# Five of the 31 taps of a causal depthwise convolution taken from TensorE to VectorE, in a decoder trunk on eight cores

## The chip, the cores and the metric

The kernel runs on the eight cores of one Trainium2 chip. Each core works alone on its own part of the batch (one prompt sequence of 2048 positions and 16 of the 128 sample sequences, 4 positions each); there is no exchange between cores. The time is that of the slowest core, in microseconds (us), as the median of several executions. Engines are called as in the profile: PE (TensorE), DVE (VectorE), ACT (ScalarE), POOL (GpSimd), SP (SyncE). All data and weights come as float32 in HBM; matmuls run in bf16 with float32 sums.

## The reference

Four layers, each a half-step SwiGLU FFN, a token mixer, and another half-step FFN, all with RMSNorm before and after. The change is in the mixer of layer 0, a Conformer convolution module:

```python
def conformer_conv(x, buf, w_in, conv_w, conv_b, ln_g, ln_b, w_out):
    a = x @ w_in                                          # (B, L, 2D)
    glu = a[..., :D_MODEL] * jax.nn.sigmoid(a[..., D_MODEL:])
    ext = jnp.concatenate([buf.astype(glu.dtype), glu], axis=1)   # (B, 30+L, D)
    c = depthwise_conv(ext, conv_w) + conv_b              # width 31, one filter a channel
    c = jax.nn.silu(layernorm(c, ln_g, ln_b))
    return c @ w_out, ext[:, -(CONV_A_WIDTH - 1):]
...
def trunk(...):                                           # D_MODEL 1024, D_FF 2816
    for i in range(DEPTH):
        f = swiglu(rmsnorm(h, g[0]), ffn_w_in[i, 0], ffn_w_down[i, 0])
        h = h + FFN_HALF * rmsnorm(f, g[1])
        xm = rmsnorm(h, g[2])
        ... m = mixer(xm): conformer_conv, short_gated_conv, chunk_gmlp, multiscale_pool
        h = h + rmsnorm(m, g[3])
        f = swiglu(rmsnorm(h, g[4]), ffn_w_in[i, 1], ffn_w_down[i, 1])
        h = h + FFN_HALF * rmsnorm(f, g[5])
```

## The kernel before

**Tiles.** Activations lie with the channels on the partitions (8 groups `c` of 128 channels) and positions along the free axis. A core's 2048 prompt positions and 64 sample positions are six tiles: tiles 0 and 1 with 384 positions, tile 2 with 256 prompt and 64 sample positions, tiles 3 and 4 with 384, tile 5 with 256. Tiles 0 to 2 (the first group) run through all four layers side by side, one in each of three slots, then tiles 3 to 5 (the second group) do; a slot goes on to its second tile when its first is done. Below, "the first tile" of a group is that in slot 0, "the last" that in slot 2.

**Weights.** All weights are cut into blocks of 128x128 ("items"), in the order in which a tile uses them (`item_plan`). They stream from HBM through a ring of 9 slots with 16 items each, by DMAs that POOL issues; a slot is loaded again when all three tiles have used it. So no tile can be more than 144 items ahead of another. `LEAD` (104, 52, 0 items) is how far ahead the first and second tile are meant to be.

**Order.** `Sched` is a list scheduler in Python. Each tile is a strand: a generator of operations, kept in a first-in first-out queue per engine. Again and again the scheduler takes, among the heads of all queues, the one that can start first by its own cost table (`c_pe`, `c_act`, `c_dve`), and of those that can start at the same time the one whose strand is furthest behind (position in the item list less `LEAD`); operations marked `hot` (the norms before and after a mixer or FFN) go ahead of the rest. The order is then fixed, and each engine runs its list in that order.

**Mixer A** (`mixer_a`, the mixer of layer 0) has, per tile: `a_in` (16 items and one gated product for each of 8 channel groups, result in `glub`, bf16, at twice its value since the gate is tanh+1); the convolution; a LayerNorm; SiLU; `a_out` (64 items); the norm after the mixer, `postnorm`. The convolution of channel group `c` is 31 matmuls whose weights are diagonal 128x128 blocks ('diag' items) and whose moving operand is `glub` shifted by one position each, all summed in one PSUM bank. The last tile of the first group has its 64 sample positions as a second set of 31 matmuls into the same bank. ACT then reads the bank twice (`f` = half of it plus the bias in float32, `sq` = its square), and DVE makes the bf16 copy `xn` of `f`. When all 8 groups are done, `tok_sums` lets PE sum `xn` and `sq` over the channels (24 or 48 matmuls with one column), DVE and POOL (`pow`) make mean and scale of them, `bcast` (float32 matmuls with 128 or 64 columns) spreads them over the partitions, and four DVE instructions over half of the channels each (128x1536 elements in a tile of 384 positions) apply them to `f`; ACT's SiLU follows. `postnorm` has the same shape with `tok_sums` over the squares, one `bcast` and four such DVE instructions (f times scale, h plus f, for each half); `prenorm` squares `h` on ACT, in two halves, before its own `tok_sums`.

Of the kernel before, what the change touches and what calls it, by code (L numbers as in the profile page):

```python
# [31 lines left out]
BI = 16  # L32
NRING = 9
MAXG = 8
SHIFT_G = (0, 1)
SCAN_G = (2, 3)
ZPAD = 16
# [20 lines left out]
def item_plan():  # L58
    plan = []
    for l in range(4):  # L60
        for s in range(2):
            if s == 1:
                if l == 0:
                    for c in range(8):
                        plan += [('a_in', kc, part * D + c * 128) for part in range(2) for kc in range(8)]
                    for c in range(8):
                        plan += [('diag', k, c * 128) for k in range(31)]
                    for m in range(8):
                        plan += [('a_out', kc, m * 128) for kc in range(8)]
                elif l == 1:  # L70
                    for c in range(8):
                        plan += [('b_in', kc, part * D + c * 128) for part in range(3) for kc in range(8)]
                    for m in range(8):
                        plan += [('b_out', kc, m * 128) for kc in range(8)]
                elif l == 2:
                    for hf in range(2):
                        for kc in range(8):
                            plan += [('c_in', kc, D + hf * 512 + q * 128) for q in range(4)]
                    for c in range(8):
                        plan += [('c_in', kc, c * 128) for kc in range(8)]  # L80
                    for m in range(8):
                        plan += [('c_out', kc, m * 128) for kc in range(8)]
                else:
                    for gi in range(4):
                        for dc in range(2):
                            plan += [('d_w%d' % gi, cc, dc * 128) for cc in range(2)]
            for j in range(NJ):
                plan += [('fi%d%d' % (l, s), kc, part * DFF + j * 128) for part in range(2) for kc in range(8)]
            for m in range(8):
                plan += [('fd%d%d' % (l, s), kc, m * 128) for kc in range(NJ)]  # L90
    return plan
# [315 lines left out]
def mkop(eng, fn, rd, wr, cost, acq=(), rel=(), gate=None, after=None, key=None, out=False, nbytes=0):  # L407
    op = Op()
    op.eng = eng
    op.fn = fn  # L410
    op.wr = list(wr) + [b for b in rd if isinstance(b, Buf) and b.pool.name == 'ps']
    op.rd = list(rd)
    op.cost = cost
    op.acq = acq
    op.gate = gate
    op.after = after
    op.key = key
    op.out = out
    op.nbytes = nbytes
    op.hot = False  # L420
    op.bufs = {b for b in op.rd + op.wr if isinstance(b, Buf)}
    for b in op.bufs:
        b.pending += 1
    for b in rel:
        b.closed = True
    return op
# [7 lines left out]
def c_dve(n):  # L434
    return 0.18 + n / 960.0

def build_program():
# [30 lines left out]
    with contextlib.ExitStack() as st:  # L468
# [25 lines left out]
        def alloc(shape, dt):  # L494
            return at(reserve(int(np.prod(shape)) * (4 if dt == F32 else 2)), shape, dt)
# [5 lines left out]
        vT = alloc([8, 64], F32)  # L501
        hg = alloc([8, 8], F32)
        dg = alloc([8], F32)
        wmT = alloc([8, 128], BF16)
        cm = alloc([8, 64], BF16)
        Tb = alloc([8, 128], F32)
# [66 lines left out]
                           key=('ldg', t.slot, hf), nbytes=4 * 128 * t.n * 4)  # L573

        def setup_late():
            for l in range(4):
                for wi, i in enumerate((1, 5)):
                    p.op('dve', I.tensor_scalar(out=hg[:, :, l * 2 + wi], in0=vT[:, :, R_NG + l * 6 + i],
                                                scalar1=0.5, scalar2=None, op0=ALU.mult),
                         reads=['vT'], writes=['hg'])  # L580
# [49 lines left out]
        def program(t):  # L630
# [178 lines left out]
            def mixer_a(lrow):  # L809
# [55 lines left out]
                               key='osas', out=True, nbytes=130e3)  # L865
                for c in range(8):
                    b = P_ps.new()
                    yield from mmg(b, 0, [glub[:, c, k:k + np_] for k in range(31)], gl_id(c), it[0], [b], cols=np_, release=not ns)
                    if ns:
                        yield from mmg(b, np_, [exts[:, c, k:k + 4, :].rearrange("p a b -> p (a b)") for k in range(31)], e_id(c), it[0], [], cols=NS)  # L870
                    it[0] += 31
                    yield mkop('act', lambda b=b, c=c: I.activation(out=f[:, c, :], in_=ps[b.i][:, 0:n], func=AF.Identity, scale=0.5, bias=vrow(c, R_ACB)),
                               [b, 'vT'], fch(c), c_act(n) + 0.1)
                    yield mkop('act', lambda b=b, c=c: I.activation(out=sq[:, c, :], in_=ps[b.i][:, 0:n], func=AF.Square, scale=0.5, bias=vrow(c, R_ACB)),
                               [b, 'vT'], gch(so, c), c_act(n) + 0.1, rel=[b])
                    yield mkop('dve', lambda c=c: I.tensor_copy(out=xn[:, c, :], in_=f[:, c, :]), fch(c), xch(c), 0.15 + n / 1900.0)
                b = P_ps.new()
                yield tok_sums(b, [xn, sq], xch(0, 8) + gch(so, 0, 8))
                yield mkop('dve', lambda: I.tensor_copy(out=S[:, 8:8 + nblk], in_=ps[b.i][:, 0:nblk]), [b], [sid], 0.2)
# [442 lines left out]
```

How the kernel before makes its waits and increments, by code:

```python
    def _emit_waits(self, eng, deps):  # L129
        for sk in sorted(deps, key=str):
            v = deps[sk]
            if sk == ('e', eng) and eng in ('pe', 'sp'):
                continue
            if self.waited[eng].get(sk, 0) >= v:
                continue
            self.waited[eng][sk] = v
            sem = self.semh[sk]
            self.streams[eng].append(lambda e, sem=sem, v=v: e.wait_ge(sem, v))
# [11 lines left out]
    def op(self, eng, fns, reads=(), writes=()):  # L150
        writes = list(writes) + [b for b in reads if b[0] == 'ps']
        deps = self._deps(reads, writes)
        self._emit_waits(eng, deps)
        if callable(fns):
            fns = [fns]
        self.ecount[eng] += 1
        c = self.ecount[eng]
        sem = self.semh[('e', eng)]
        for f in fns[:-1]:
            self.streams[eng].append(f)
        last = fns[-1]
        self.streams[eng].append(lambda e, last=last, sem=sem: last(e).then_inc(sem, 1))
        tok = (('e', eng), c)
        self._record(tok, reads, writes)
        return tok
# [1 line left out]
    def dma(self, q, pairs, key, reads=(), writes=()):  # L167
# [4 lines left out]
            self.semh[sk] = self.stack.enter_context(self.nc.semaphore("ds_%d" % len(self.semh)))  # L172
            self.dcount[sk] = 0
        sem = self.semh[sk]
        for out, in_ in pairs:
            self.dcount[sk] += 16
            self.streams[q].append(lambda e, out=out, in_=in_, sem=sem: e.dma_start(out=out, in_=in_).then_inc(sem, 16))
        tok = (sk, self.dcount[sk])
        self._record(tok, reads, writes)
```

## Time and profile before

| | |
|---|---|
| median of 3 executions (lowest, highest) | 5048.81 us (5040.6, 5201.47) |
| profiled execution, slowest core's time | 5047.8 us |
| its span in the profile | 5046.3 us |
| spans of the eight cores | 5019.2 to 5046.3 us |
| mean granted TensorE clock, slowest core | 0.983 |
| busy: PE, DVE, ACT, POOL | 96%, 32%, 32%, 10% |

The span is what the hardware profiler saw between the first and the last instruction of the slowest core (core 1); the execution's own time is 1.5 us longer. Busy times of PE come from matmuls that overlap each other in the pipeline, so that the mean time of one matmul is longer than the distance at which matmuls follow each other. All rows below are of core 1. In the profile every instruction made by the recording layer has the line of that helper, so groups are told apart by operation and shape.

### The profile page before, as it was taken

The page shows a single profiled execution, that of the slowest core. Times are in us where ns is not written, and L with a number is a line of the kernel's source. Part 1 is how long each engine was busy: PE and PEld are TensorE (multiplying, and loading weights), DVE is VectorE, ACT ScalarE, POOL GpSimd, SP SyncE. Part 2 cuts the span into 40 slices and gives each one's busy share as a digit, 9 for nine tenths or more (in the row PEclk, how much of TensorE's full clock was granted, in tenths as well). Part 3 has the DMA queues.
Part 4 walks back from the last instruction along what each step waited for, and adds up shares of the span by engine and source line. Part 5 has one row for each costly group of instructions (what it writes and reads, how often), then busy time and mean ns, then how long its engine had stood idle before and what let it go on. Part 6 is the DMA issues. An engine that isn't in the chain of part 4 may idle for free.

```text
span 5046.3 us, 91568 instructions; the slowest of 8 cores (5019.2 to 5046.3 us)
## 1 busy us (share of the span) xinstructions
PE 4864.8 (96%) x35588; PEld 3234.3 (64%) x35588; DVE 1635.1 (32%) x2697; ACT 1612.6 (32%) x3154; POOL 494.2 (10%) x826
## 2 busy tenths in 40 slices
PE   7999999999999999998989998999999999999898
PEld 5666666666666566665556666666666666666566
DVE  2142413174141631416222214131641416222432
ACT  2233322243232532325222325232332326232522
POOL 1010001010010100101000101010110101010100
PEclk9999999999999999998999999999999999999899
DMA  6443343433434334342464443444434443344333
GB/s 129 72 73 68 62 73 64 74 68 63 72 65 72 68 63 72 66 72 48 72 138 97 78 73 59 76 72 76 72 68 76 74 78 68 68 72 80 60 60 84
DMA packets 118391, 371.27 MB, mean 74 GB/s; under 512 B 15312, under 2 KB 35216, under 8 KB 117968
## 3 DMA queue, kind: packets, MB, share of 16 engines
q0 software_dynamic: 93712, 337.94, 39.2%
q1 hardware_dynamic: 24256, 27.46, 1.9%
q8 instruction: 293, 4.80, 0.4%
q14 instruction: 130, 1.06, 0.1%
HBM read 692.78 MB, written 12.19 MB: 140 GB/s over the span
## 4 chain that ended last, share of the span: by engine, by line
PE 91%; DMA 4%; DVE 2%; issue 2%; ACT 1%; POOL 0%; POOLq 0%; SPq 0%; DVEq 0%; ACTq 0%
PE ps L220 91%; DMA big<-wall 3%; DVE big L220 2%; DMA big<-xp 1%; ACT big L220 1%; DMA big<-xs 0%; DMA big<-sa 0%; POOL big L220 0%; SPq L177 0%; POOLq L191 0%; DVEq L138 0%; POOL big L177 0%; POOLq L138 0%; ACTq L138 0%; SPq L138 0%
## 5 line engine op out<-in xcount | busy, mean ns | idle before, releaser
L220 PE MATMUL ps<-big 128*128 128x384 bf16 (+6 forms) x35588 | 4864.8, 297 | 173.0 <-ACT big L220 75.7
L220 PEld LDWEIGHTS ps<-big 128*128 128x128 bf16 (+1 forms) x35588 | 3234.3, 101 | 1803.3 <-issue 226.3
L220 ACT ACTIVATE big<-ps 128x384 f32<-128x384 f32 (+6 forms) x1762 | 813.6, 466 | 2103.3 <-PE ps L220 2042.5
L220 DVE TENSOR_TENSOR big<-ps,big 128x384 bf16<-128x384 f32 (+4 forms) x1160 | 603.0, 521 | 2178.5 <-PE ps L220 2122.3
L220 ACT ACTIVATE big<-ps,big 128x384 f32<-128x384 f32 (+2 forms) x720 | 393.7, 553 | 1065.9 <-PE ps L220 1056.3
L177 POOL DMA_DIRECT2D big<-wall x642 | 346.2, 540 | 3585.9 <-PE ps L220 3566.9
L220 ACT ACTIVATE big<-big 128x384 bf16<-128x384 f32 (+12 forms) x667 | 433.4, 693 | 236.4 <-DVE big L220 204.2
L220 DVE TENSOR_TENSOR big<-big,ps 128x1536 f32<-128x1536 f32 (+2 forms) x234 | 377.6, 1618 | 172.2 <-PE ps L220 169.4
L220 DVE TENSOR_TENSOR big<-big 128x1536 f32<-128x1536 f32 (+15 forms) x233 | 269.0, 1156 | 11.1 <-DVE big L220 0.2
L220 DVE TENSOR_SCALAR big<-ps 128x3 f32<-128x3 f32 (+1 forms) x144 | 22.8, 158 | 691.0 <-PE ps L220 689.7
L220 DVE SCALAR_TENSOR_TENSOR big<-big,ps 128x384 bf16<-128x384 f32 (+7 forms) x392 | 208.7, 539 | 103.1 <-ACT big L220 70.6
L220 POOL TENSOR_TENSOR big<-big 128x3 f32<-128x3 f32 (+2 forms) x167 | 143.2, 858 | 922.1 <-DVE big L220 921.7
L220 DVE SCALAR_TENSOR_TENSOR big<-big 128x384 f32<-128x384 f32 (+9 forms) x167 | 76.2, 460 | 18.8 <-POOL big L220 9.6
L220 DVE CAST big<-big 128x384 bf16<-128x384 f32 (+2 forms) x48 | 16.5, 344 | 157.3 <-ACT big L220 157.1
L220 DVE SCALAR_TENSOR_TENSOR big<-ps,big 128x384 f32<-128x384 f32 (+4 forms) x70 | 33.1, 476 | 24.3 <-PE ps L220 22.3
L220 DVE TENSOR_SCALAR big<-big 128x384 f32<-128x384 f32 (+7 forms) x91 | 28.1, 311 | 10.3 <-DMA big<-sa 4.2
L220 DVE BATCH_NORM_STATS2 big<-big 128x6 f32<-128x512 f32 (+1 forms) x34 | 23.3, 689 | 11.3 <-ACT big L220 10.9
L220 DVE TENSOR_TENSOR_SCAN big<-big 128x399 f32<-128x399 f32 (+1 forms) x24 | 21.4, 892 | 0.2 <-issue 0.2
L220 ACT ACT_TABLE_LOAD x5 | 6.4, 1283 | 14.8 <-DMA big<-xp 9.8
L220 DVE COPY big<-ps 128x3 f32<-128x3 f32 (+1 forms) x6 | 1.0, 160 | 27.5 <-PE ps L220 27.5
L220 DVE BATCH_NORM_AGGREGATE big<-big 128x2 f32<-128x12 f32 (+1 forms) x17 | 3.5, 203 | 0.7
L220 POOL TENSOR_SCALAR_AFFINE_SELECT big<-big 128x128 bf16<-128x128 bf16 (+1 forms) x9 | 2.6, 291 | 9.5 <-DMA big<-cms 8.5
(9 smaller groups left out, 4.9 us busy)
## 6 DMA issues: line engine op xcount, KB each, us to landing
big<-wall POOLq DMA_DIRECT2D x642, 512.0 KB, 5.5
big<-xp SPq DMA_DIRECT2D x12, 768.0 KB, 14.0
yp<-big SPq DMA_DIRECT2D x8, 768.0 KB, 5.8
big<-xp SPq DMA_DIRECT2D x6, 512.0 KB, 10.8
yp<-big SPq DMA_DIRECT2D x4, 512.0 KB, 3.1
o_sa_s<-sa SPq DMA_DIRECT2D x1, 1664.0 KB, 16.0
big<-sa POOLq DMA_DIRECT2D x1, 960.0 KB, 10.7
big<-sp SPq DMA_DIRECT2D x1, 960.0 KB, 10.2
```

The costliest lines, as they stand in the source:

```text
L177: self.streams[q].append(lambda e, out=out, in_=in_, sem=sem: e.dma_start(out=out, in_=in_).then_inc(sem, 16))
L220: return lambda e: getattr(e, name)(*args, **kwargs)
```

## The change

In mixer A, taps 5 to 30 stay on PE, as 26 diagonal matmuls. Taps 0 to 4 (`VT = 5`) become five DVE instructions for each channel group: a tensor_scalar (tap 0 times `glub`, plus the bias) and four scalar_tensor_tensor, each of which multiplies the shifted bf16 `glub` by the tap's weight and adds the float32 sum so far, in a buffer of the pool `dv` (4 buffers, shared by the three tiles). The tile with sample positions has five more for them, in turn with the others. A further scalar_tensor_tensor adds half of the PSUM bank to that sum and writes `f`. ACT, which read the bank twice, now reads `f` twice, for the bf16 copy `xn` and for the square; DVE's own copy goes. The 40 'diag' items of the five taps leave the weight stream. `hw` holds the halved tap weights. The pooling mixer is untouched: the shifted matmuls and scans of the title of the change are in the kernel before as well.

```diff
+VT = 5
...
                     for c in range(8):
-                        plan += [('diag', k, c * 128) for k in range(31)]
+                        plan += [('diag', k, c * 128) for k in range(VT, 31)]
...
                 for c in range(8):
                     b = P_ps.new()
-                    yield from mmg(b, 0, [glub[:, c, k:k + np_] for k in range(31)], gl_id(c), it[0], [b], cols=np_, release=not ns)
+                    d = P_dv.new()
+                    for k in range(VT):
+                        for part in (['p', 's'] if ns else ['p']):
...
+                                if k == 0:
+                                    return I.tensor_scalar(out=o, in0=src, scalar1=hw[:, c, 0:1], scalar2=vrow(c, R_ACB), op0=ALU.mult, op1=ALU.add)
+                                return I.scalar_tensor_tensor(out=o, in0=src, scalar=hw[:, c, k:k + 1], in1=o, op0=ALU.mult, op1=ALU.add)
+                            yield mkop('dve', fn, rd + ['hw', 'vT'] + ([d] if k else []), [d], c_dve(w_) + 0.04, acq=[d] if k == 0 and part == 'p' else [])
+                    yield from mmg(b, 0, [glub[:, c, k:k + np_] for k in range(VT, 31)], gl_id(c), it[0], [b], cols=np_, release=not ns)
                     if ns:
-                        yield from mmg(b, np_, [exts[:, c, k:k + 4, :].rearrange("p a b -> p (a b)") for k in range(31)], e_id(c), it[0], [], cols=NS)
-                    it[0] += 31
-                    yield mkop('act', lambda b=b, c=c: I.activation(out=f[:, c, :], in_=ps[b.i][:, 0:n], func=AF.Identity, scale=0.5, bias=vrow(c, R_ACB)),
-                               [b, 'vT'], fch(c), c_act(n) + 0.1)
-                    yield mkop('act', lambda b=b, c=c: I.activation(out=sq[:, c, :], in_=ps[b.i][:, 0:n], func=AF.Square, scale=0.5, bias=vrow(c, R_ACB)),
-                               [b, 'vT'], gch(so, c), c_act(n) + 0.1, rel=[b])
-                    yield mkop('dve', lambda c=c: I.tensor_copy(out=xn[:, c, :], in_=f[:, c, :]), fch(c), xch(c), 0.15 + n / 1900.0)
+                        yield from mmg(b, np_, [exts[:, c, k:k + 4, :].rearrange("p a b -> p (a b)") for k in range(VT, 31)], e_id(c), it[0], [], cols=NS)
+                    it[0] += 31 - VT
+                    yield mkop('dve', lambda b=b, c=c, d=d: I.scalar_tensor_tensor(out=f[:, c, :], in0=ps[b.i][:, 0:n], scalar=0.5, in1=at(dv_off[d.i], [n], F32),
+                                                                                   op0=ALU.mult, op1=ALU.add), [b, d], fch(c), c_dve(n) + 0.04, rel=[b, d])
+                    yield mkop('act', lambda c=c: I.activation(out=xn[:, c, :], in_=f[:, c, :], func=AF.Copy), fch(c), xch(c), c_act(n, False))
+                    yield mkop('act', lambda c=c: I.activation(out=sq[:, c, :], in_=f[:, c, :], func=AF.Square), fch(c), gch(so, c), c_act(n, False))
```

The scheduler makes another order of this. Three places follow.

**Place 1**, PE, first group, where its last tile ends the convolution. 128x1 rows are `tok_sums`, 128x128 and single 128x64 rows `bcast`, 128x64 x31 or x26 and 128x256 rows the last tile's convolution, 128x384 rows `a_out` of the second tile and the FFN of the first. Before:

```order
L220 MATMUL ps<-big 128x64 x31
L220 MATMUL ps<-big 128x1 x48
L220 MATMUL ps<-big 128x384 x16
L220 MATMUL ps<-big 128x1 x24
L220 MATMUL ps<-big 128x384 x16
L220 MATMUL ps<-big 128x128 x3
L220 MATMUL ps<-big 128x384 x24
L220 MATMUL ps<-big 128x128 x2
L220 MATMUL ps<-big 128x64
L220 MATMUL ps<-big 128x128 x2
L220 MATMUL ps<-big 128x64
L220 MATMUL ps<-big 128x384 x48
```

The LayerNorm sums of the last tile (x48) came right behind its convolution; 56 matmuls with 384 columns stand between them and the two `bcast`, and 48 behind these. The same place now:

```order
L221 MATMUL ps<-big 128x128 x6
L221 MATMUL ps<-big 128x256 x7
L221 MATMUL ps<-big 128x128 x3
L221 MATMUL ps<-big 128x64 x26
L221 MATMUL ps<-big 128x256 x26
L221 MATMUL ps<-big 128x64 x26
L221 MATMUL ps<-big 128x1 x24
L221 MATMUL ps<-big 128x384 x16
L221 MATMUL ps<-big 128x128 x3
L221 MATMUL ps<-big 128x384 x88
L221 MATMUL ps<-big 128x1 x48
```

The first row is the `bcast` of the second tile's LayerNorm, the third that of the first tile's `postnorm`; the x24 behind the convolution are the sums of the first tile's next `prenorm`, and the last tile's LayerNorm sums (x48) moved behind 104 matmuls with 384 columns.

**Place 2**, PE, right behind that. The first x24 are the sums of the second tile's `postnorm`, then come the two `bcast` of the last tile's LayerNorm, the FFN of the first tile (x8), the `bcast` of that `postnorm` (x3), the FFN again, the sums of the second tile's `prenorm` (x24), and `a_out` of the last tile (128x320):

```order
L221 MATMUL ps<-big 128x384 x24
L221 MATMUL ps<-big 128x1 x24
L221 MATMUL ps<-big 128x128 x2
L221 MATMUL ps<-big 128x64
L221 MATMUL ps<-big 128x128 x2
L221 MATMUL ps<-big 128x64
L221 MATMUL ps<-big 128x384 x8
L221 MATMUL ps<-big 128x128 x3
L221 MATMUL ps<-big 128x384 x8
L221 MATMUL ps<-big 128x1 x24
L221 MATMUL ps<-big 128x320 x16
```

Behind the LayerNorm `bcast` stand 16 matmuls instead of 48, and the second tile's `postnorm` moved from behind them to the same place. In the second group both places look alike, with 256 columns for the last tile: between the `postnorm` `bcast` and the sums of the `prenorm` stand only 7 matmuls with 256 columns, the LayerNorm sums (x32) stand behind 104 matmuls instead of together with those of the `prenorm`, and 16 matmuls stand behind the LayerNorm `bcast`.

**Place 3**, DVE now, first group, in the middle of the convolution: the taps of a tile with 384 positions in turn with those of the last tile (128x256 and 128x64).

```order
L221 SCALAR_TENSOR_TENSOR big<-ps,big 128x320
L221 SCALAR_TENSOR_TENSOR big<-big 128x384
L221 TENSOR_SCALAR big<-big 128x256
L221 SCALAR_TENSOR_TENSOR big<-big 128x384
L221 TENSOR_SCALAR big<-big 128x64
L221 SCALAR_TENSOR_TENSOR big<-big 128x384
L221 SCALAR_TENSOR_TENSOR big<-big 128x256
L221 TENSOR_SCALAR big<-big 128x384
L221 SCALAR_TENSOR_TENSOR big<-big 128x64
L221 SCALAR_TENSOR_TENSOR big<-big 128x384
L221 SCALAR_TENSOR_TENSOR big<-big 128x256
```

A tap's instruction seldom stands right behind the one whose sum it needs. Of the scheduler's rules one is met here: the taps of channel group c+1 stand behind the instruction that joins PSUM and taps of group c, since a tile's DVE operations keep their order.

## Rows read from the trace of the kernel before

**Rows 1.** The page: span, busy time, and the chain that ended last.
```profile
span 5046.3 us, 91568 instructions; the slowest of 8 cores (5019.2 to 5046.3 us)
...
PE 4864.8 (96%) x35588; PEld 3234.3 (64%) x35588; DVE 1635.1 (32%) x2697; ACT 1612.6 (32%) x3154; POOL 494.2 (10%) x826
...
PE 91%; DMA 4%; DVE 2%; issue 2%; ACT 1%; POOL 0%; POOLq 0%; SPq 0%; DVEq 0%; ACTq 0%
```

**Rows 2.** PE by shape, second group's convolution (2963 to 3018 us): count, busy, mean ns.
```profile
L220 PE MATMUL ps<-big 128*128 128x384 bf16 x253 | 44.0, 325 | 0.0
L220 PE MATMUL ps<-big 128*128 128x256 bf16 x128 | 16.8, 272 | 0.0
```

**Rows 3.** By shape, whole span: sample matmuls, and DVE and ACT operations like the new ones.
```profile
L220 DVE SCALAR_TENSOR_TENSOR big<-big 128x384 f32<-128x384 f32 x64 | 39.2, 615 | 3.8 <-DVE big L220 0.5
L220 DVE SCALAR_TENSOR_TENSOR big<-ps,big 128x384 f32<-128x384 f32 x32 | 19.6, 614 | 16.3 <-PE ps L220 16.0
L220 DVE SCALAR_TENSOR_TENSOR big<-big 128x256 f32<-128x256 f32 x32 | 15.4, 482 | 2.1
L220 PE MATMUL ps<-big 128*128 128x64 bf16 x272 | 13.5, 194 | 0.0
L220 DVE TENSOR_SCALAR big<-big 128x384 f32<-128x384 f32 x32 | 13.3, 418 | 1.7
L220 DVE CAST big<-big 128x384 bf16<-128x384 f32 x32 | 11.5, 360 | 127.6 <-ACT big L220 127.5
L220 DVE SCALAR_TENSOR_TENSOR big<-big 128x64 f32<-128x64 f32 x16 | 4.5, 283 | 1.4
```

**Rows 4.** DVE in order of time, in mixer B: taps of another convolution.
```profile
1039.49 0.61 DVE L220 SCALAR_TENSOR_TENSOR big<-big 128x384 f32<-128x384 f32 x1
1040.02 0.61 DVE L220 SCALAR_TENSOR_TENSOR big<-big,ps 128x384 bf16<-128x384 f32 x1
...
1042.19 0.43 DVE L220 TENSOR_SCALAR big<-big 128x384 f32<-128x384 f32 x1
1042.73 1.34 DVE L220 SCALAR_TENSOR_TENSOR big<-big 128x384 f32<-128x384 f32 x2
```

**Rows 5.** Stretches: PE, PEld, DVE, ACT, POOL busy, granted clock, DMA.
```profile
435.00:485.00 50.00, 50.00 (x559) 37.63 (x558) 16.12 (x24) 23.14 (x43) 6.32 (x10) 1.00 0.45 81
```

**Rows 6.** PE in order of time at the end of mixer A, both groups; in brackets the wait.
```profile
492.14 8.14 PE L220 MATMUL ps<-big 128*128 128x1 bf16 x94 [6.71 <-DVE big L220]
...
3069.87 0.99 PE L220 MATMUL ps<-big 128*128 128x1 bf16 x32 [11.04 <-ACT big L220]
3071.36 26.90 PE L220 MATMUL ps<-big 128*128 128x1 bf16 x198 [0.50 <-ACT big L220]
3098.43 0.91 PE L220 MATMUL ps<-big 128*128 128x128 f32 x6 [0.16 <-POOL big L220]
```

**Rows 7.** DVE in order of time there: the run of wide norm instructions.
```profile
479.75 1.75 DVE L220 TENSOR_TENSOR big<-big,ps 128x1536 f32<-128x1536 f32 x1 [0.49 <-PE ps L220]
...
481.68 6.75 DVE L220 TENSOR_TENSOR big<-big,ps 128x1536 f32<-128x1536 f32 x4
...
3093.54 3.68 DVE L220 TENSOR_TENSOR big<-big,ps 128x1024 f32<-128x1024 f32 x3 [0.17 <-DVE big L220]
```

**Rows 8.** By shape, whole span: ACT's half of a square, and DVE 128x1280.
```profile
L220 ACT ACTIVATE big<-big 128x1536 bf16<-128x1536 f32 x96 | 142.2, 1481 | 84.3 <-DVE big L220 58.9 <-DMA big<-xp 25.3
...
L220 DVE TENSOR_TENSOR big<-big,ps 128x1280 f32<-128x1280 f32 x39 | 57.8, 1485 | 25.8 <-PE ps L220 25.4 <-DVE big L220 0.2
```

**Rows 9.** Stretches behind those two waits; the granted clock is the third number from the end.
```profile
492.00:496.00 4.00, 3.85 (x57) 2.53 (x58) 2.31 (x5) 1.88 (x2) 0.88 (x1) 0.50 0.09 16
496.00:500.00 4.00, 4.00 (x39) 2.32 (x38) 0.16 (x1) 2.15 (x4) 0.29 (x1) 0.66 0.02 4
...
3070.00:3074.00 4.00, 3.50 (x63) 2.43 (x62) 0.80 (x5) 1.82 (x2) 1.54 (x2) 0.50 0.03 6
3074.00:3080.00 6.00, 6.00 (x35) 3.66 (x34) 2.39 (x3) 3.47 (x7) 0.00 (x0) 0.85 0.00 0
```

**Rows 10.** POOL's small powers: in mixer B (1000 to 1130 us), then in the FFNs (560 to 940).
```profile
L220 POOL TENSOR_TENSOR big<-big 128x3 f32<-128x3 f32 x7 | 6.5, 923 | 31.1 <-DVE big L220 31.1
...
L220 POOL TENSOR_TENSOR big<-big 128x3 f32<-128x3 f32 x6 | 5.2, 873 | 37.9 <-DVE big L220 37.9
```

More of the change, by code:

```diff
@@ L503, in build_program @@
         dg = alloc([8], F32)
+        hw = alloc([8, VT], F32)
         wmT = alloc([8, 128], BF16)
@@ L575, in setup_late @@
         def setup_late():
+            p.op('dve', I.tensor_scalar(out=hw[:, :, :], in0=vT[:, :, R_ACW:R_ACW + VT], scalar1=0.5, scalar2=None, op0=ALU.mult),
+                 reads=['vT'], writes=['hw'])
             for l in range(4):
@@ L874, in mixer_a, with fn @@
-                    yield mkop('act', lambda b=b, c=c: I.activation(out=sq[:, c, :], in_=ps[b.i][:, 0:n], func=AF.Square, scale=0.5, bias=vrow(c, R_ACB)),
-                               [b, 'vT'], gch(so, c), c_act(n) + 0.1, rel=[b])
-                    yield mkop('dve', lambda c=c: I.tensor_copy(out=xn[:, c, :], in_=f[:, c, :]), fch(c), xch(c), 0.15 + n / 1900.0)
+                    d = P_dv.new()
+                    for k in range(VT):
+                        for part in (['p', 's'] if ns else ['p']):
+                            if part == 'p':
+                                src, rd, w_ = glub[:, c, k:k + np_], gl_id(c), np_
+                            else:
+                                src, rd, w_ = exts[:, c, k:k + 4, :].rearrange("p a b -> p (a b)"), e_id(c), NS
+                            def fn(k=k, src=src, part=part, c=c, d=d):
+                                o = at(dv_off[d.i], [n], F32)[:, 0:np_] if part == 'p' else at(dv_off[d.i], [n], F32)[:, np_:n]
+                                if k == 0:
+                                    return I.tensor_scalar(out=o, in0=src, scalar1=hw[:, c, 0:1], scalar2=vrow(c, R_ACB), op0=ALU.mult, op1=ALU.add)
+                                return I.scalar_tensor_tensor(out=o, in0=src, scalar=hw[:, c, k:k + 1], in1=o, op0=ALU.mult, op1=ALU.add)
+                            yield mkop('dve', fn, rd + ['hw', 'vT'] + ([d] if k else []), [d], c_dve(w_) + 0.04, acq=[d] if k == 0 and part == 'p' else [])
```

## The prediction

> **What bounds the kernel now.** I read the page first [rows 1]: PE is busy 96% of the span and is 91% of the chain that ended last, so time is saved by fewer matmuls, as long as no new wait of PE takes it back. DVE is busy 32%, which is a mean over stages. So I next looked at the stage that changes. In the second group's convolution PE never waits, and its two shapes give the price of a matmul in a row: 253 with 384 columns and 128 with 256 fill 55 us [rows 2]; with 256 columns at two thirds of 384, 253p + 128(2/3)p = 55 gives p = 0.163 us and 0.108 us. The means of 325 and 272 ns there are pipeline length, not distance. Last I read PE's waits at the end of mixer A [rows 6]: 6.7 us in the first group, 11.0 and 0.5 in the second. There PE has run out of work, since all three tiles stand at a norm, and DVE is the engine that is late.
>
> **Matmuls that go.** Five taps by 8 channel groups are 40 matmuls per tile and part: 4 tiles with 384 columns, 160 x 0.163 = 26.0 us; 2 tiles with 256, 80 x 0.108 = 8.7 us; 40 sample matmuls with 64 columns. A 64-column one costs between 0.027 us (by its columns) and 0.050 (13.5 us for 272 of them, [rows 3]); I take 0.03, since that is the rate of the wider ones, and get 1.2 us. All of it lies on PE's path. **Sum: -35.9 us** (-36.7 at the other end).
>
> **DVE work that comes.** A tap with 384 positions is like the taps of mixer B: 0.615 us as scalar_tensor_tensor, 0.418 as tensor_scalar; with 256 positions 0.482, with 64 0.283; joining PSUM and taps 0.614 [rows 3]. What counts is the distance between starts. Two that don't need each other start 0.53 us apart; a chain is slower: tensor_scalar to the next tap 0.54, and two chained taps fill 1.34 us, 0.72 apart [rows 4]. So per round (one channel group of all three tiles of the first group) DVE needs at least 2 x (0.33 + 5 x 0.53) + 3.3 = 9.3 us, where 0.33 and the 3.3 of the tile with samples are durations less the same 0.085 of overlap. If each tap waits for the one before, it needs 2 x (0.54 + 4 x 0.72 + 0.53) + 5.2 = 13.1 us. PE's round was 31 x 0.464 = 14.4 us and becomes 26 x 0.464 = 12.1 us. The new order sets taps of different tiles in turn (place 3), so I take the lower end, about 9.5 us: DVE then is busy near 80% of the convolution instead of a third [rows 5], but PE does not wait for it. In the second group the bounds are 8.1 and 11.1 us against 26 x 0.434 = 11.3. Whole span: about +150 us of DVE, all beside PE.
>
> For chained instructions the Trainium skill (VectorE: DVE Perf Modes, The DRAIN you can't avoid) says that a semaphore after each instruction costs nothing extra. The rows differ here, 0.72 us chained against 0.53 us not; by the page the upper bound of the round would be the lower one, 9.3 us, and the rival below that rests on the upper one would go.
>
> **ACT and the joined result.** ACT reads `f` twice where it read PSUM twice, and DVE's cast (0.360 us, [rows 3]) gives way to the join (0.614): a quarter of a microsecond more before `tok_sums`, once a tile, at places where PE has other tiles' work. I cost it at nothing; if that cover is gone, it is 6 x 0.25 = 1.5 us. The 40 items less are two and a half ring loads per group, on a queue that PE waits little for: nothing.
>
> **The end of the mixer, first wait.** DVE's run of eight wide norm instructions (second tile's LayerNorm, first tile's `postnorm`) starts one every 1.67 us (6.75 us for four, each 1.75, [rows 7]): 13.4 us. Half a square on ACT follows, 1.5 us [rows 8], and hand-offs of 0.3; PE's next sums come 15.2 us after the run began. What PE has meanwhile in the new order (place 1): two `bcast` ends (0.9 us), 7 x 0.108, then the last convolution, 26 x (0.03 + 0.108 + 0.03) = 4.4 us, and the short wait for POOL: some 6.4 us. The wait is 15.2 - 6.4 = 8.8 us, and with 0.4 us for the scale 9.3 against 6.7 before, **+2.6**. In the second group only 13 x 0.108 and the `bcast` are left, 2.3 us: 12.9 against 11.0 before, **+1.9**. The taps themselves make DVE late here only in one way: the last join of the last tile, and the taps before it, stand behind the run.
>
> **The end of the mixer, second wait.** This is where I expect the gain to go. Because of that late join the last tile's LayerNorm sums now come 104 matmuls later, and the first tile, which filled PE meanwhile, gets to the end of its 144 items. The `bcast` of this LayerNorm then has 16 matmuls behind it (place 2) instead of 48 and `a_out`, and DVE has eight wide instructions in one run again: four with 128x1280 (1.485 us each, [rows 8], so 1.40 apart) and four with 1536, 12.3 us, with ACT's 1.5 and 0.2 us 14.0. PE has `bcast` (0.9) and 16 x 0.163 = 2.6: **+10.5 us**. In the second group four of 1.13 (three in 3.68 us, [rows 7], less what overlaps) and four of 1.67 are 11.2 us, so 12.9 - 3.5 = 9.4 us, where before there was 0.2 [rows 6]: **+9.2**. Bounds: 0, if the LayerNorm's half of the run is done before the `postnorm` half is ready, and 14.0 each.
>
> **The clock.** Behind each of the two waits of before the granted clock was at half for a while: 0.50 over 492 to 496 us and 0.66 over 496 to 500, which is 1.2 instead of 2.4 GHz for 4 + 2.7 = 6.7 us, and 4 + 1.8 us from 3070 on [rows 9]; that costs half, 3.2 us a wait. Two new waits: **+6.4 us**. The first two waits stay and keep their price.
>
> **Sum** against the profiled execution: 5047.8 - 35.9 + 2.6 + 1.9 + 10.5 + 9.2 + 6.4 = 5042.5. The median of the runs is 1 us above that execution: **5044 us**. A measurement of this kernel tells 2% from no change, 101 us, and nearly three times the removed matmuls would be needed for that.
>
> **Rivals.**
> *The second wait does not come.* DVE in the trace is quicker than the scheduler's table has it (0.53 or 0.72 us where the table plus its hand-off gives 0.82 for a chained tap), so the late LayerNorm may run before the `postnorm` that is merged with it. Then 5047.8 - 35.9 + 4.5 = 5016.4, 5018 us as a median; if the first wait does not grow either, 5013. For it speaks the queue order of DVE, in which two LayerNorm instructions stand first; against it, that PE's own order puts them within 16 matmuls of each other.
>
> *DVE bounds the convolution: slower than before.* Place: the rounds of the first group and the LayerNorm of each group's first tile, which falls into the convolution. If taps really start chained, the round takes 13.1 us against PE's 12.1, 8 x 1.0 us, and the LayerNorm run (4 x 1.67 = 6.7 us) is no longer hidden in either group, 13.4 us: 5044 + 21 = 5065. It decides from a mean round of 12.4 us on, at which the 5 us that are left of the gain are spent (16 rounds, 0.3 us each). Reading bf16 at odd offsets, which no tap in the trace does, could bring that about; the order in turns speaks against it.
>
> *DVE and POOL hinder each other.* Where mixer B's taps ran, POOL's power took 0.923 us, elsewhere 0.873 [rows 10], so 0.05 us a piece, 18 powers in both stages, 1 us at most. The Trainium skill (SBUF — State Buffer, Who interferes with whom) says that a DVE instruction with two SBUF inputs, as each new tap has, contends with a GpSimd instruction that reads SBUF, and that of a contending pair one fully blocks; the row shows a twentieth of that. As a mechanism here, each of the 18 powers stands behind one tap, 0.615 us: +11 us, 5055 us.
>
> That the change does less than it says is excluded: PE's order shows 26 matmuls a group.
>
> **Chances.** Forecast with both second waits (5034 to 5054) 0.50; without the second waits (5012 to 5028) 0.22; DVE-bound (5058 to 5090) 0.12; POOL hindered (5050 to 5060) 0.06; something between, one second wait or other idle PE time, 0.10. The range 5014 to 5060 takes in the first, most of the second, the last two, and leaves out some 0.2. The second wait sets the width: 0 to 14 us twice, and its clock. Faster or slower by over 2% would need 4947 or 5150: 0.01 for faster, 0.02 for slower, 0.97 for the same.
>
> **What the changed profile would show.** Right: PE with 280 matmuls less and about 36 us less busy time, apart from what a slower clock adds; DVE near 1785 us; no waits of PE on DVE within the convolutions; at the end of mixer A, in each group, two waits of some 9 to 13 us about 40 us apart, each with a stretch at half clock behind it. Wrong: if only one such wait is there, the time is near 5018; if PE waits in the middle of the rounds, or the joins come over 12 us apart per tile, DVE is the bound. A wrong prediction would most likely come from the order of the last tile's LayerNorm against the second tile's `postnorm`, which rests on a few tenths of a microsecond.

## The result and the profile after

The changed kernel takes 5011.67 us (median of 6, 5009.0 to 5021.6), the kernel before 5046.33 us (median of 6); the ratio is 0.9932, 95% interval 0.9922 to 0.9943. That is 0.7% faster, "same" by a limit of 2%, and 2.3 us below the lower end of the range. The profiled execution took 5011.25 us. All eight cores gained: their spans were 5019.2 to 5046.3 us and are 4986.4 to 5009.7, on average 5034.6 and 4997.5, 37.1 us less. Executions in which the cores of one die ran at a lowered clock are left out of all ratios and of the times given for experiments, but two of them are in the 5046.33 us, which would be 5042.5 without them.

The page after, the lines that answer to [rows 1]:

```profile
span 5009.7 us, 91537 instructions; the slowest of 8 cores (4986.4 to 5009.7 us)
...
PE 4829.4 (96%) x35308; PEld 3209.1 (64%) x35308; DVE 1763.0 (35%) x2978; ACT 1601.4 (32%) x3154; POOL 491.7 (10%) x820
...
PE 92%; DMA 3%; issue 2%; DVE 2%; ACT 1%; POOL 0%; SPq 0%; POOLq 0%; DVEq 0%; ACTq 0%
```

280 matmuls and 35.4 us of PE's busy time are gone. Part of that is the clock, so a second count, the mean of the eight cores with each busy stretch taken at full clock: 4814.5 us before and 4778.2 after, 36.3 less. DVE has 128 us more, not 150. Next PE in order of time at the end of mixer A, first group and then second, as in [rows 6]; in brackets the wait ahead of each piece:

```profile
478.61 30.31 PE L221 MATMUL ps<-big 128*128 128x1 bf16 x264 [9.16 <-ACT big L221]
519.42 10.76 PE L221 MATMUL ps<-big 128*128 128x1 bf16 x86 [10.50 <-ACT big L221]
...
3028.11 0.78 PE L221 MATMUL ps<-big 128*128 128x1 bf16 x24 [11.30 <-ACT big L221]
3030.40 29.95 PE L221 MATMUL ps<-big 128*128 128x128 f32 x220 [1.52 <-POOL big L221]
3070.01 9.72 PE L221 MATMUL ps<-big 128*128 128x1 bf16 x94 [9.66 <-ACT big L221]
```

Both second waits are there, 41 and 42 us behind the first ones. The engine named is ACT, but what it squares came late from DVE. DVE in order of time, to be read beside [rows 7]: the run before the first wait, and the one of LayerNorm and `postnorm` merged before the second.

```profile
463.09 1.75 DVE L221 TENSOR_TENSOR big<-big,ps 128x1536 f32<-128x1536 f32 x1 [0.39 <-PE ps L221]
465.01 5.08 DVE L221 TENSOR_TENSOR big<-big,ps 128x1536 f32<-128x1536 f32 x3 [0.17 <-DVE big L221]
...
475.01 1.75 DVE L221 TENSOR_TENSOR big<-big 128x1536 f32<-128x1536 f32 x1
...
505.09 1.49 DVE L221 TENSOR_TENSOR big<-big,ps 128x1280 f32<-128x1280 f32 x1 [0.56 <-PE ps L221]
506.76 4.55 DVE L221 TENSOR_TENSOR big<-big,ps 128x1280 f32<-128x1280 f32 x3 [0.17 <-DVE big L221]
...
515.95 1.75 DVE L221 TENSOR_TENSOR big<-big 128x1536 f32<-128x1536 f32 x1
```

Stretches in the convolutions and behind the four waits (busy of PE, PEld, DVE, ACT, POOL, granted clock, DMA), as in [rows 5, 9]:

```profile
380.00:470.00 90.00, 89.45 (x898) 64.67 (x896) 70.85 (x158) 32.45 (x67) 9.24 (x16) 1.00 0.37 66
478.00:484.00 6.00, 5.39 (x45) 3.39 (x46) 3.67 (x10) 3.14 (x7) 0.87 (x1) 0.62 0.42 85
...
519.00:523.00 4.00, 3.58 (x36) 2.29 (x37) 0.16 (x1) 1.35 (x3) 0.85 (x1) 0.50 0.00 0
523.00:529.00 6.00, 6.00 (x45) 4.46 (x44) 3.71 (x5) 4.38 (x10) 1.12 (x2) 0.96 0.42 62
...
3028.00:3032.00 4.00, 2.38 (x31) 2.26 (x32) 0.54 (x3) 3.11 (x6) 0.88 (x1) 0.50 0.01 4
3032.00:3040.00 8.00, 8.00 (x40) 4.32 (x38) 4.21 (x5) 5.13 (x11) 0.00 (x0) 0.77 0.00 0
...
3070.00:3074.00 4.00, 3.99 (x44) 3.17 (x45) 0.16 (x1) 1.30 (x4) 0.85 (x1) 0.59 0.00 0
3074.00:3080.00 6.00, 5.73 (x53) 4.95 (x50) 4.10 (x5) 4.93 (x12) 1.65 (x3) 1.00 0.71 124
```

DVE is busy 79% of the first convolution, and PE never waits for it there. By shape, the new operations; in the second row 32 are older ones of 0.613 us and the 32 that join PSUM and taps take 0.557:

```profile
L221 DVE SCALAR_TENSOR_TENSOR big<-big 128x384 f32<-128x384 bf16 x128 | 76.2, 612 | 1.6
L221 DVE SCALAR_TENSOR_TENSOR big<-ps,big 128x384 f32<-128x384 f32 x64 | 37.4, 585 | 42.5 <-PE ps L221 41.9
L221 DVE SCALAR_TENSOR_TENSOR big<-big 128x256 f32<-128x256 bf16 x64 | 30.7, 479 | 2.0 <-DVE big L221 0.3
L221 DVE TENSOR_SCALAR big<-big 128x384 f32<-128x384 bf16 x32 | 15.0, 472 | 0.0
```

So mixer A went much as forecast, and yet the kernel is 32 us faster than forecast. Most of the rest came from stages in which the change has no instruction. PE's waits on core 1 in layers 0 to 3 of the first group (us in total, times, longest), before from 560 to 2270 us:

```profile
PE ps L220 <- DVE big L220: 18.5, 8, 3.8
PE ps L220 <- ACT big L220: 4.7, 5, 2.3
```

and after, over the same stages (545 to 2260 us):

```profile
PE ps L221 <- DVE big L221: 9.9, 4, 3.8
PE ps L221 <- ACT big L221: 1.5, 2, 0.7
```

This is no chance of one core: over the eight cores the DVE line is 18.5 to 18.9 us before (8 times on each) and 9.9 to 10.7 after. What vanished are waits of about 2 us at norms, such as these two of the kernel before:

```profile
1210.65 7.77 PE L220 MATMUL ps<-big 128*128 128x320 bf16 x56 [2.01 <-DVE big L220]
...
1464.81 7.77 PE L220 MATMUL ps<-big 128*128 128x320 bf16 x56 [2.01 <-DVE big L220]
```

Core 1 alone shows a further thing: before, between the groups, one load of the next tile's input came late, and PE waited 14.5 us behind it.

```profile
2638.90 1.48 ACT L220 ACTIVATE big<-big 128x1536 bf16<-128x1536 f32 x1 [12.97 <-DMA big<-xp]
...
2640.64 8.26 PE L220 MATMUL ps<-big 128*128 128x1 bf16 x61 [14.49 <-ACT big L220]
```

On the other seven cores PE's longest wait between 2240 and 2900 us was 4.4 to 5.7 us. So the accounts below are means over eight cores, not core 1's.

### The profile page after: what moved, and what is told of

Same layout as the page of the kernel before. It is cut to its first block, busy times and chain, and to the rows that moved or that the text cites. A ratio compares the mean times of both kernels' runs of the same rounds, so it can differ in the third digit from the quotient of the medians.

```text
span 5009.7 us, 91537 instructions; the slowest of 8 cores (4986.4 to 5009.7 us)
## 1 busy us (share of the span) xinstructions
PE 4829.4 (96%) x35308; PEld 3209.1 (64%) x35308; DVE 1763.0 (35%) x2978; ACT 1601.4 (32%) x3154; POOL 491.7 (10%) x820
## 4 chain that ended last, share of the span: by engine, by line
PE 92%; DMA 3%; issue 2%; DVE 2%; ACT 1%; POOL 0%; SPq 0%; POOLq 0%; DVEq 0%; ACTq 0%
PE ps L221 92%; DMA big<-wall 2%; DVE big L221 2%; ACT big L221 1%; DMA big<-xs 1%; DMA big<-xp 0%; POOL big L221 0%; SPq L178 0%; POOLq L192 0%; DVEq L139 0%; POOL big L178 0%; POOLq L139 0%; ACTq L139 0%; SPq L139 0%
## 5 line engine op out<-in xcount | busy, mean ns | idle before, releaser
L221 PE MATMUL ps<-big 128*128 128x384 bf16 (+5 forms) x35308 | 4829.4, 298 | 171.9 <-ACT big L221 91.7
L221 ACT ACTIVATE big<-ps,big 128x384 f32<-128x384 f32 (+2 forms) x624 | 341.8, 554 | 932.5 <-PE ps L221 927.3
L221 ACT ACTIVATE big<-big 128x384 bf16<-128x384 f32 (+9 forms) x763 | 474.5, 667 | 332.6 <-DVE big L221 300.6
L221 DVE SCALAR_TENSOR_TENSOR big<-big 128x384 f32<-128x384 bf16 (+10 forms) x391 | 183.6, 498 | 19.7 <-POOL big L221 6.7
L221 DVE SCALAR_TENSOR_TENSOR big<-ps,big 128x384 f32<-128x384 f32 (+5 forms) x118 | 58.2, 494 | 57.6 <-PE ps L221 55.6
L221 DVE TENSOR_SCALAR big<-big 128x384 f32<-128x384 f32 (+11 forms) x148 | 51.9, 354 | 10.5 <-DMA big<-sa 3.7
L221 DVE BATCH_NORM_STATS2 big<-big 128x6 f32<-128x512 f32 (+1 forms) x34 | 23.4, 689 | 12.2 <-ACT big L221 11.7
## 6 DMA issues: line engine op xcount, KB each, us to landing
big<-sp SPq DMA_DIRECT2D x1, 960.0 KB, 13.1
```

The lines of the kernel that those rows point to most:

```text
L221: return lambda e: getattr(e, name)(*args, **kwargs)
```

## The experiments

Times are medians of the slowest core; the ratio (with its 95% interval) is to the kernel before on the same chip, which took about 5049 us there. Each time rests on few executions: 2 in kernel 1 and in six taps with unused items, 3 to 6 in the others.

**The question.** What was it that changed outside mixer A? The weight stream lost 40 items, which is 2.5 blocks of the ring. Before, mixer A's convolution has 31 x 8 = 248 items, 15.5 blocks, so everything behind it starts in the middle of a block; after, 26 x 8 = 208 are 13 blocks, and everything behind starts at an edge (all other stages are whole blocks). A ring slot is loaded again only when all tiles have used its whole block. The theory: with the last tile at a norm in the middle of a block, the tiles ahead may go 144 - 8 = 136 items on, at an edge 144; two tiles by 8 items by 0.163 us are 2.6 us less work to cover each norm. The rival: the norms moved against each other by the 5 taps' shorter convolution itself.

**1. The kernel before with 8 unused items.** They are zeros that come with their block and are never multiplied; they only shift what follows by half a block.

```diff
                         plan += [('diag', k, c * 128) for k in range(31)]
+                    plan += [('pad', 0, 0)] * 8
...
+                it[0] += 8
                 b = P_ps.new()
                 yield tok_sums(b, [xn, sq], xch(0, 8) + gch(so, 0, 8))
...
+        if name == 'pad':
+            continue
```

> The kernel before, all 31 taps on TensorE, with 8 items that nobody uses put into the weight stream behind the diagonal items. Block-phase theory: the changed kernel took 40 items (two and a half ring blocks) out of the stream, so all that follows mixer A starts at a block's edge, where it started in the middle of one; the tiles then may be 144 instead of 136 items apart when the last one stands at a norm, and PE waits less there. It expects PE's idle time outside mixer A to fall as in the changed kernel (mean of the cores: from 19 to 20 us less, with some 7 us less for the slow clock), so 5020 to 5026 us, 0.4 to 0.5% below the kernel before, with no tap moved. Rival, the distances theory (the tiles leave mixer A at other distances because of the taps on VectorE): idle time outside mixer A as before, 5046 us. Rival, chance: a reordering of this kind moves the time by a few us either way.

Measured: 5025.8 us, ratio 0.9955 (0.9937 to 0.9972). With all 31 taps on PE, 8 items that do nothing give 0.45%, as the block theory had it. The kernel loads 642 blocks, as many as the one before (the changed kernel 636), so it isn't the number of loads. PE's waits from 560 to 2270 us on its slowest core:

```profile
PE ps L221 <- DVE big L221: 10.0, 4, 3.8
...
PE ps L221 <- ACT big L221: 1.8, 3, 0.7
```

**2. The changed kernel with the same 8 items**, which puts it back in the middle of a block.

> The changed kernel with the same 8 unused items, which puts what follows mixer A back into the middle of a block. Block-phase theory: the waits outside mixer A come back, 5012 + 20 to 27 = 5032 to 5039 us, with the waits of mixer A as in the changed kernel. Distances theory: 5012 us.

Measured: 5037.0 us, ratio 0.9975 (0.9964 to 0.9986), 25 us slower than the changed kernel (22 by the ratios). The waits outside mixer A are those of the kernel before:

```profile
PE ps L222 <- DVE big L222: 18.2, 8, 3.8
...
PE ps L222 <- ACT big L222: 5.2, 5, 2.3
```

Together 1 and 2 show that 8 unused items make and unmake the difference outside mixer A, with and without the taps. One part of the forecast for 2 missed: mixer A did not stay as in the changed kernel, its order changed too and it lost 16.6 us less (36.5 against 53.1 in the account below). So the time of the slowest core, in the forecast range, flatters the theory; the mean span of the cores, over the executions of each, rose by 19 us (4996.7 to 5015.4).

**3. The LayerNorm of mixer A as `hot`** in the changed kernel. In the scheduler it then goes ahead of other work, like the norms around it. The second wait rested on the last tile's LayerNorm standing late; if so, this removes it.

```diff
+                def ln():
                     b = P_ps.new()
                     yield tok_sums(b, [xn, sq], xch(0, 8) + gch(so, 0, 8))
...
+                yield from hot(ln())
```

> The changed kernel with mixer A's LayerNorm (its sums, scale, broadcasts and four wide VectorE instructions) marked hot, as all other norms are, so that it goes ahead of the FFN of the first tile; nothing is computed otherwise. Theory: PE's second wait in mixer A (10.5 and 9.7 us in the changed kernel, each with about 3 us of slow clock) comes from the late sums of the last tile, so it goes in both groups: 5012 - 20 - 6 = 4986 us. Rival: VectorE has the same wide work to do there, and the wait only moves to the postnorm or prenorm of another tile: 5005 to 5012 us.

Measured: 4980.3 us, ratio 0.9866 (0.9852 to 0.9881), the fastest of all. PE in order of time there, first group, on its slowest core:

```profile
449.65 19.39 PE L221 MATMUL ps<-big 128*128 128x384 bf16 x219 [0.42 <-ACT big L221]
469.44 2.43 PE L221 MATMUL ps<-big 128*128 128x128 f32 x39 [0.39 <-POOL big L221]
472.80 11.16 PE L221 MATMUL ps<-big 128*128 128x384 bf16 x88 [0.93 <-ACT big L221]
484.15 2.08 PE L221 MATMUL ps<-big 128*128 128x128 f32 x54 [0.19 <-POOL big L221]
489.93 70.24 PE L221 MATMUL ps<-big 128*128 128x384 bf16 x530 [3.69 <-DVE big L221]
```

5.6 us of waits in place of 19.7, where the forecast had only the second one go. Neither wait was forced by the taps' work, which is the same here; another order avoids both.

**4. What the taps alone are worth.** The kernel before with the 8 unused items and the `hot` LayerNorm: as 3, but with 31 taps on PE.

> All 31 taps on TensorE, with the 8 unused items (block's edge) and the hot LayerNorm: what is left between this and the hot_ln kernel is the five taps alone. If the taps are worth their matmuls, 35.9 us, with equal waits: 4980 + 36 = 5016 us. If the taps' load on VectorE costs about as much as the order in mixer A gave back before (some 20 us), 4995 to 5005 us.

Measured: 5015.8 us, ratio 0.9929 (0.9912 to 0.9947). From here to 3 is the taps alone, at the same place in the block and without second waits: 5015.8 - 4980.3 = 35.5 us, against the 35.9 of the sum. By the ratios it is 0.0063 x 5049 = 32 us, with intervals of some 8 us each way at either end, so that the two agree to half a microsecond is luck. In the traces PE has 35.2 us less work at full clock (mean of eight cores, 4814.3 to 4779.1).

**5. How many taps.** Only `VT = 5` changes, in kernel 3; where the items would end in the middle of a block, the 8 unused ones are added, save in the last kernel of this section.

```diff
-VT = 5
+VT = 3
```

Three taps with the `hot` LayerNorm:

> Three taps on VectorE with the hot LayerNorm, at a block's edge. PE has 14.4 us more than with five taps. If VectorE costs nothing at five: 4980 + 14 = 4994 us. If VectorE already delays PE at five taps (rounds of 9.5 of 12 us, and the norms' runs on top), less than that or nothing is lost: 4980 to 4988 us.

Measured: 4992.6 us, 0.9884 (0.9866 to 0.9902), as if DVE cost nothing at five.

Four taps, `hot`, unused items:

> Four taps, hot LayerNorm, 8 unused items (edge of a block). If each tap up to five is worth its matmuls, 7.2 us: 4987 us, between three taps (4991) and five (4980). If four already gives all there is, because VectorE's run at the end of the mixer takes back what the fifth saves: 4980 us or less.

Measured: 4991.9 us, 0.9881 (0.9861 to 0.9901): no better than three, and 5 us above what it should be; the difference is within what these few runs resolve, so neither forecast is borne out or refused.

Six taps, `hot`, unused items:

> Six taps on VectorE, LayerNorm hot, and 8 unused items behind the diagonal blocks, so that what follows mixer A stands at the edge of a ring block as it does with five taps. Five taps with a hot LayerNorm gave 4980 us, seven 5024. By the independent price of a tap (0.53 us) VectorE needs 11.0 us a round in the first group against TensorE's 25 x 0.464 = 11.6, so it isn't the bound yet and the sixth tap is worth its 7.2 us of matmuls: about 4973 us. Rival: VectorE is full already, since the LayerNorm of the first tile and the norms share it with the rounds; then the 13.4 us of wide LayerNorm instructions are no longer hidden: 4986 us or more.

Measured: 4993.0 and 4997.0 us in two executions, so about 0.989: 15 us slower than five taps, where 7 us faster had been worked out; it is the rival's side. In the first group PE loses little in the rounds (0.74 us), but 10.9 us behind them (on core 1):

```profile
443.64 18.57 PE L222 MATMUL ps<-big 128*128 128x384 bf16 x229 [0.74 <-ACT big L222]
473.07 28.76 PE L222 MATMUL ps<-big 128*128 128x384 bf16 x248 [10.86 <-ACT big L222]
```

Seven taps, `hot`:

> Seven taps with the hot LayerNorm. VectorE-bound theory: the round stays bound by VectorE, so the hot LayerNorm can't help there, 5005 to 5030 us, slower than hot_ln. Rival, order theory: with the LayerNorm ahead the order is good again, 4980 - 14 = 4966 us.

Measured: 5023.0 us, 0.9946 (0.9929 to 0.9964), 43 us slower than five: in the range of the VectorE-bound theory, and far from the 4966 of the order theory.

Six taps, `hot`, without the unused items, a second test of the theory on blocks in other orders:

> The same without the 8 unused items: 48 items are 3 ring blocks, so everything behind mixer A stands in the middle of a block, as in the kernel before. If that position is what cost time there, this is 20 to 26 us slower than the same kernel with the unused items, and TensorE waits some 23 us for VectorE and ScalarE between 560 and 2270 us, in 13 waits, instead of some 12 in 7. If the earlier differences came from something else in those orders, the two agree within 5 us.

Measured: 5022.7 us, 0.9948 (0.993 to 0.9966), 28 us slower than with them. PE's waits from 560 to 2270 us on its slowest core:

```profile
PE ps L221 <- DVE big L221: 18.1, 8, 3.8
PE ps L221 <- ACT big L221: 4.0, 4, 2.3
```

The total forecast for the thirteen waits was 23 us, and twelve with 22.1 came. With the unused items there were seven with 12.1.

**6. Seven taps without `hot`.**

> Seven taps on VectorE instead of five; the items behind start at a block's edge as with five. PE has 112 matmuls less, 2 x 7.2 = 14.4 us. If VectorE does not bound the convolution: 4997 to 5000 us. VectorE's round of the first group, by the distances of the trace of before, is then 12.2 us (independent starts) to 17.5 us (chained) against PE's 24 x 0.464 = 11.1 us, so the theory that the round counts expects PE to wait for VectorE within the convolution and the time to rise to 5015 us or more.

Measured: 5036.4 us, 0.9972 (0.996 to 0.9985), and PE waits for DVE within the convolution, as the round theory expects (by the prices of the prediction its round is 12.6 us, not 12.2).

**7. The work of seven taps on VectorE, with the matmuls of five.** Two further instructions a channel group multiply by zero weights, so VectorE does the work of seven taps and TensorE keeps its 26.

```diff
-        hw = alloc([8, VT], F32)
+        hw = alloc([8, VT + 2], F32)
...
-                    for k in range(VT):
+                    for k in range(VT + 2):
```

> The changed kernel with two more taps' instructions on VectorE for each channel group (two scalar_tensor_tensor with weight zero, four in the tile with samples), so VectorE's work is that of seven taps, while TensorE keeps its 26 matmuls. VectorE-bound theory: at seven taps' work VectorE sets the pace of the convolution, so the time rises to that of the seven-tap kernel or above it, 5035 to 5050 us, with PE waiting for VectorE within the rounds. Rival, the order theory (seven taps were slower because the scheduler made a worse order with 24 matmuls a group, not because of VectorE's work): near 5012 us.

Measured: 5022.3 us, 0.9945 (0.9927 to 0.9963). Neither forecast came. The work of two more taps costs 11 us, not none and not 23 or more. And it is 14 us faster than 6, which has the same DVE work and 14 us fewer matmuls. If the amount of DVE work set the pace, the two would take the same time; so it does not explain the last 14 us of 6, and of what was varied only the order is left. One place where the order hurts, at core 1 of kernel 6:

```profile
428.89 0.16 DVE L221 COPY big<-ps 128x3 f32<-128x3 f32 x1 [10.21 <-PE ps L221]
...
438.99 7.24 PE L221 MATMUL ps<-big 128*128 128x256 bf16 x59 [4.96 <-DVE big L221]
```

The COPY is the first step of the first tile's LayerNorm. On DVE it stands ahead of taps, and its sums stand late in PE's order, so DVE idles 10.2 us in the middle of its fullest stage; then PE waits 5 us for DVE, where the wide LayerNorm instructions and a join stand behind the COPY. In kernel 7 the same COPY waits 2.6 us. But this place alone is not the 14 us, since seven taps with `hot` (5023.0 us) has it too, with the same two waits:

```profile
435.77 0.16 DVE L221 COPY big<-ps 128x3 f32<-128x3 f32 x1 [10.21 <-PE ps L221]
...
445.87 18.73 PE L221 MATMUL ps<-big 128*128 128x256 bf16 x160 [4.96 <-DVE big L221]
```

Where in the order the rest of the 14 us comes from is not shown. How much of the loss with six and seven taps is DVE's work and how much the order, no run separates, because each of these edits makes another order: the two kernels at 5022 and 5023 us would fit a bound by DVE, while in all of them DVE itself waits for PE, 14 to 18 us between 380 and 480 us.

**The account.** PE's idle time plus what a granted clock below full cost while PE worked (stretch times one minus clock), summed over the trace of each core, mean of eight, in us. "Behind" is everything after mixer A of the first group, except mixer A of the second. The entries depend on where a stage is cut: another cut gives each of them 3 to 5 us more, and the differences between rows the same within 1.5 us.

| kernel | place in block | mixer A | behind |
|---|---|---|---|
| before | middle | 25.8 | 156.2 |
| changed | edge | 53.1 | 130.4 |
| 1: before, 8 unused | edge | 30.6 | 124.6 |
| 2: changed, 8 unused | middle | 36.5 | 157.7 |
| 3: changed, hot | edge | 22.2 | 132.9 |
| 4: 31 taps on PE, hot | edge | 22.0 | 125.2 |
| 5: three, four taps, hot | edge | 19.4, 25.8 | 129.5, 129.8 |
| 5: six, seven taps, hot | edge | 40.4, 76.7 | 130.4, 129.2 |
| 5: six taps, hot, no unused | middle | 37.5 | 158.6 |
| 6: seven taps | edge | 89.1 | 128.3 |
| 7: work of seven | edge | 62.8 | 129.9 |

The last column knows only two values, 156 to 159 and 125 to 133, and the place in the block decides between them. Within 125 to 133 it does not follow the number of taps; what these do besides their matmuls is in the column ahead of it.

## Why the prediction was wrong

**The step that failed** is the half sentence on the weight stream: "The 40 items less are two and a half ring loads per group, on a queue that PE waits little for: nothing." The loads indeed cost nothing (they went from 642 to 636, three a group, since the last block of a group is only half full before). But the half block moved every later stage from the middle of a ring block to its edge, and that took 156.2 - 130.4 = 25.8 us of waits and slow clock away, all over the four layers. The sum had no term for anything outside mixer A. With that term it would have been 5044 - 26 = 5018 us; of the 6 us left, 3.3 are in mixer A, mostly the clock, and 2.7 are the difference named under what stays open. That the half block is the cause is shown by kernels 1, 2 and the pair with six taps. That it acts through the 136 instead of 144 items is argued from the ring's code and from the length of the waits that vanished (2.0 us, against 2.6 worked out). No run changed the reach without the place, for instance by a ring of another length, and the unused items also shift the positions by which the scheduler compares tiles, as long as one tile is past them and another is not.

**Matmuls that go: right.** 280 fewer; 36.3 us less work at full clock, forecast 35.9; 32 to 35.5 us between kernels 4 and 3, with some 8 us of scatter.

**The end of the mixer: right.** The waits were forecast at 9.3 and 10.5 us in the first group and came as 9.16 and 10.50; in the second at 12.9 and 9.4, and came as 11.30 + 1.52 and 9.66 + 0.96. Kernel 3 shows that another order avoids them. All of mixer A got 27.3 us dearer (25.8 to 53.1); forecast were 30.6 with the clock.

**The clock: mechanism right, size too large.** Behind each new wait the granted clock was at 0.50 or 0.59 for 4 us, 1.2 GHz for most of it, and at 0.96 or 1.00 behind that: 4 x 0.50 = 2.0 and 4 x 0.41 = 1.6 us, not 3.2 each. The four waits together cost 6 x 0.38 + 2.0 + (4 x 0.50 + 8 x 0.23) + 1.6 = 9.8 us, against 6.3 before by [rows 9]; the term of +6.4 was worth +3.5. (Both counts take PE as busy throughout; with only its busy time, the mean of eight cores goes from 6.0 to 10.0 us in mixer A.)

**DVE's round: right in its lower end.** The first taps count the channel groups. On DVE after, by shape, 380 to 440 us:

```profile
L221 DVE TENSOR_SCALAR big<-big 128x384 f32<-128x384 bf16 x9 | 4.2, 472 | 0.0
L221 DVE TENSOR_SCALAR big<-big 128x256 f32<-128x256 bf16 x5 | 2.0, 405 | 0.0
```

That is 14 of three a round, 4.7 rounds, in the 48.1 us for which DVE is busy there: 10.3 us a round. In it are 3.1 us of two wide norm instructions and 0.8 of the last gated product; without them it is 9.5, as taken, and far from 13.1. PE is busy all the 60 us. The 150 us for DVE were too high by 22, since durations were added where starts overlap by 0.085 us.

**The rivals.** "The second wait does not come", 5018 us, lies nearest the time, and for the wrong reason: the waits came. DVE-bound did not happen with five taps. But its threshold can't be relied on. It was to decide "from a mean round of 12.4 us on"; six taps need 11.0 us by the same prices, against 11.6 of PE, and already lose 15 us. They lose it at the end, not in the rounds: PE waits 10.9 us behind the last convolution. That this is a backlog of DVE is not shown; there DVE's run of wide instructions goes from 460.2 to 473.9 us, no later than with five taps (460.7 to 476.3), and DVE has waited 2.0 us for PE shortly before. What differs is that it makes eight wide instructions almost without a break, where with five taps joins and taps stand between them and PE has other work. POOL: in the convolution its three powers took 0.955 us on average (0.907, 1.110 and 0.849), elsewhere 0.869, nothing in the sum. The rows below are 380 to 470 and 560 to 940 us, after:

```profile
L221 POOL TENSOR_TENSOR big<-big 128x3 f32<-128x3 f32 x3 | 2.9, 955 | 7.7 <-DVE big L221 7.7
...
L221 POOL TENSOR_TENSOR big<-big 128x3 f32<-128x3 f32 x7 | 6.1, 869 | 46.7 <-DVE big L221 46.7
```

The Trainium skill (SBUF — State Buffer, Who interferes with whom) has one of a contending pair fully blocked. The trace does not bear out the price that the prediction made of it, 0.615 us for each power: the longest of the three is 0.24 us above the mean elsewhere, the shortest is below it, though taps ran beside all three, and no tap of 384 positions took more than 0.621 us. Whether the longest met such a block the rows do not tell. (Beside the 0.615 us, the 0.05 of [rows 10] is a twelfth; a twentieth is its share of the power's own 0.873.)

**What stays open:** four taps being no better than three (within the runs' scatter), the 2.7 us by which the eight cores' mean gained more than 35.9 - 27.3 + 25.8 = 34.4, of which 0.4 lie in the matmuls and 1.2 ahead of mixer A; how the place in the block acts; and what bounds six and seven taps.

## What to carry to other kernels

When an edit changes the length of a stream that a ring serves in blocks, work out where every later stage then stands in a block; that place is a property of the whole kernel, here worth 0.5%, and can be set almost for nothing by unused items. Measure the edit at an equal place, or its gain is mixed with it. Work for an idle engine can stop paying before its rounds fill up, as here with six taps, so try the amounts on either side. In an order fixed beforehand, one early small instruction that waits for another engine can hold back what stands behind it (10.2 us here), so look for such waits on engines that are not the bound. Five taps of 31, with the LayerNorm given precedence, were best at 4980 us.

## What the runs showed of the hardware

- A wait of PE of 9 to 11 us was followed by 4 to 6 us at a mean granted clock of 0.50 to 0.62, and the cost was 1.6 to 3.8 us, different from wait to wait.
- A DVE multiply-add reads bf16 at odd offsets without loss: 0.603 to 0.621 us for 384 elements in all 128 taps, even and odd, and 0.615 for float32. The tensor_scalar from bf16, which also adds a bias per partition, took longer than that of [rows 3], 0.472 against 0.418 us; which of the two differences makes it was not tried.
- A single core waited 13 us for one late load of a tile's input while its seven neighbours had no such wait, a third of the whole effect here; eight cores in one profile are eight samples, and their mean is the better witness.
